# Hybrid encoder layer: recurrent states from side-by-side halves, queries stored under the scores, and products of ones during the first weight loads

**Profile.** How to read it: one execution, slowest core, us unless ns; L and a number is a source line. 1 busy time by engine, 2 the same in 40 slices (tenths; PEclk the granted TensorE clock), 3 DMA queues, 4 the chain that set the end, 5 groups by cost and what they waited for, 6 DMA issues and landing times.

```text
span 353.3 us, 4834 instructions; the slowest of 8 cores (350.6 to 353.3 us)
## 1 busy us (share of the span) xinstructions
PE 335.1 (95%) x1868; PEld 285.8 (81%) x1868; DVE 255.0 (72%) x309; ACT 231.2 (65%) x328; POOL 9.7 (3%) x11
## 2 busy tenths in 40 slices
PE   1599999999999999999999999999999999999992
PEld 1599989997888888897998888887778888888881
DVE  1544899777779864666589658596897997887743
ACT  3568778876278624445678286756689977797713
POOL 0000000000000018000000000000000000000000
PEclk9999999999999999999999999999999999999997
DMA  7998995449630030747999979977999999999601
GB/s 158 300 333 287 295 299 170 119 135 278 188 114 1 1 104 17 182 138 180 259 310 296 307 249 267 314 240 204 308 329 334 330 330 336 344 333 333 211 0 59
DMA packets 13526, 79.42 MB, mean 225 GB/s; under 512 B 1632, under 2 KB 1856, under 8 KB 5440
## 3 DMA queue, kind: packets, MB, share of 16 engines
q1 hardware_dynamic: 13360, 79.10, 73.0%
q10 hardware_dynamic: 144, 0.02, 0.0%
HBM read 78.59 MB, written 0.52 MB: 224 GB/s over the span
## 4 chain that ended last, share of the span: by engine, by line
PE 94%; DMA 3%; ACT 1%; DVE 0%; SPq 0%; issue 0%; DVEq 0%; ACTq 0%
PE ps L1445 29%; PE ps L1447 28%; PE ps L1446 28%; PE ps L1609 3%; DMA w_raw<-wk_in 3%; PE ps L1666 1%; PE ps L1501 1%; PE ps L1670 1%; PE ps L1505 1%; PE ps L1489 1%; PE ps L1644 1%; PE ps L1657 0%; PE ps L1481 0%; SPq L550 0%; SPq L549 0%
## 5 line engine op out<-in xcount | busy, mean ns | idle before, releaser
L1018 DVE TENSOR_TENSOR w_raw_lo<-w_raw,w_hi 128x2048 fp32r<-128x2048 f32 x61 | 137.4, 2285 | 13.5 <-ACT w_hi L615 13.4
L615 ACT ACTIVATE w_hi<-w_raw 128x2048 fp32r<-128x2048 f32 x62 | 116.6, 1907 | 9.1 <-DMA w_raw<-w_in 9.0
L1445 PE MATMUL ps<-w_hi,a_hi 128*128 128x512 f32 (+1 forms) x232 | 92.5, 399 | 11.3 <-DVE w_raw_lo L1136 11.0
L1446 PE MATMUL ps<-w_raw_lo,a_hi 128*128 128x512 f32 (+1 forms) x232 | 90.5, 390 | 0.0
L1445 PEld LDWEIGHTS ps<-w_hi,a_hi 128*128 128x128 f32 x232 | 44.6, 192 | 21.7 <-issue 9.1
L1447 PE MATMUL ps<-w_hi,own_x_lo 128*128 128x512 f32 (+2 forms) x136 | 52.9, 389 | 0.0
L1446 PEld LDWEIGHTS ps<-w_raw_lo,a_hi 128*128 128x128 f32 x232 | 44.8, 193 | 8.3
L1447 PE MATMUL ps<-w_hi,a_lo 128*128 128x512 f32 x96 | 37.7, 393 | 0.0
L1445 PE MATMUL ps<-w_hi,xt_hi 128*128 128x272 f32 x112 | 33.8, 302 | 0.0
L1447 PE MATMUL ps<-w_hi,xt_raw_lo 128*128 128x272 f32 x112 | 31.9, 285 | 0.0
L1446 PE MATMUL ps<-w_raw_lo,xt_hi 128*128 128x272 f32 x112 | 31.9, 285 | 0.0
(11 more groups left out here) (217 smaller groups left out, 535.6 us busy)
## 6 DMA issues: line engine op xcount, KB each, us to landing
w_raw<-w_in SPq DMA_DIRECT2D x62, 1024.0 KB, 11.7
xt_raw<-xt_in SPq DMA_DIRECT2D x7, 512.0 KB, 6.5
xr_raw<-xr_in SPq DMA_DIRECT2D x7, 512.0 KB, 10.6
w_raw<-wk_in SPq DMA_DIRECT2D x3, 528.0 KB, 11.8
mem_raw<-mem_in SPq DMA_DIRECT2D x1, 1024.0 KB, 5.5
w_raw<-wk_in SPq DMA_DIRECT2D x2, 264.0 KB, 6.2
own_x<-xt_in SPq DMA_DIRECT2D x2, 256.0 KB, 5.0
h<-x_in SPq DMA_DIRECT2D x1, 512.0 KB, 11.7
```

The source lines that it names most:

```text
L615: return A.activation(dst, src, ACT.Copy, scale=scale)
L1018: V.tensor_tensor(lo_of(u), raw_of(u), hi_of(u).bitcast(F32), ALU.subtract).then_inc(w_lo_ready, 1)
L1445: T.matmul(dst, a_hi, b_hi, start=start, stop=False)
L1446: T.matmul(dst, a_hi, b_lo, start=False, stop=False)
```

**Old kernel.**

| | before |
|---|---|
| time, median of 3 runs (range) | 354.63 us (354.43 to 354.67) |
| time of the profiled execution | 355.09 us |
| its span on the slowest core | 353.3 us |
| TensorE (PE) busy | 335.1 us, 95% |
| VectorE (DVE) busy | 255.0 us, 72% |
| ScalarE (ACT) busy | 231.2 us, 65% |
| waits of PE named by a releaser | 11.0 us in 3 waits, all for the first key weights |
| chain that ended last | PE 94%, DMA 3%, ACT 1% |

**Task.**

```python
def gla_group(q, k, v, g_lr, w_gate, b_gate):
    ...
    attn = jnp.where(lower, a_lo, a_up)
    intra = jnp.einsum('bhnij,bhnjv->bhniv', attn, vc)
    contrib = jnp.einsum('bhnjk,bhnjv->bhnkv', kc * jnp.exp(b_last - bcum), vc)
    decay = jnp.moveaxis(jnp.exp(b_last[:, :, :, 0, :]), 2, 0)[..., None]
    s_prev = carry_states(decay, jnp.moveaxis(contrib, 2, 0))
    inter = jnp.einsum('bhnik,bhnkv->bhniv', qc * eb, s_prev)
    return from_chunks(intra + inter).astype(v.dtype)

def reference(x, mem, ...):
    ...
    h = h + parallel_mixer(rmsnorm(h, norm_mix_g[l]), ...)
    h = h + cross_attention(rmsnorm(h, norm_x_g[l]), rmsnorm(mem, norm_mem_g[l]), ...)
    h = h + squared_relu_mlp(rmsnorm(h, norm_ffn_g[l]), ffn_w1[l], ffn_w2[l])
    return rmsnorm(h, final_norm_g)
```

**Modification.** Before, a head pair's state takes three products per slice, each with 128 stationary columns (two heads) and 256 moving ones. Now the stationary side holds one head's 64 high columns beside its 64 low ones, and the moving side holds the head's 128 low and 128 high weight columns: one product per head and slice, whose useful quarters ScalarE and VectorE move and add (`first_state`). The buffer `vs` holds a chunk's values in 64 partitions and the state in the other 64; the queries are copied into the parts of `at` that lie beside the chunk's scores, which are zero between chunks. So one product over 128 partitions gives a chunk's output, where before there was one for the scores of both chunks and one per chunk for the query and state. TensorE also multiplies a tile of ones: 18 times at the start, and 7, 4 and 1 times ahead of its wait for the key weights of slices 1, 2 and 3. These results are read by nothing.

```diff
+ONES_BEFORE = {1: 7, 2: 4, 3: 1}
...
-            tt_hi = sb("tt_hi", [P, KT, 512], F32R, r1)
-            tt_lo = sb("tt_lo", [P, KT, 512], F32R, r1)
+            tt = sb("tt", [P, KT, 2 * HEADS, 2, DK], F32R, r1)
...
-                ret_t = sb("ret_t", [P, 6, P], F32, mixer)
+                ret_t = sb("ret_t", [P, 4, P], F32, mixer)
                 at = sb("at", [P, 2 * HEADS, P], F32, mixer)
-                v_own = sb("v_own", [P, D], F32, mixer)
-                state = sb("state", [P, 2, 4, DV], F32, mixer)
+                vs = sb("vs", [P, 2, D], F32, mixer)
...
-        def two_banks(bank):
-
-
-            return ps[:, bank:bank + 2, 0:2 * P].rearrange("p a (b c) -> p b a c", b=2)
+        def two_banks(bank, col=0, rows=slice(0, P)):
+
+
+            return ps[rows, bank:bank + 2, col:col + 2 * P].rearrange("p a (b c) -> p b a c", b=2)
+
+        def state_part(rows, bank, e):
+
+            return ps[rows, bank:bank + 2, :].rearrange("p b (a e c) -> p (b a) e c", a=2, e=2)[:, :, e, :]
+
+        def place_queries(g, turned, move):
+
+            for r in range(2):
+                for e in range(2):
+                    there, cols = slice((1 - e) * DK, (2 - e) * DK), slice(e * CHUNK, (e + 1) * CHUNK)
+                    dst = at[there, g * HEADS:(g + 1) * HEADS, cols].rearrange("p (b a) c -> p b a c", b=2)[:, :, r, :]
+                    last = move(dst, turned(r)[:, :, cols])
+            return last
...
-                copy(tt_hi[:, f, :], ps[:, T_BANK[f % 3], :], gains[:, G_MIX + f:G_MIX + f + 1]).then_inc(t_hi_ready, 1)
+                copy(tt[:, f, :, 0, :], heads(ps[:, T_BANK[f % 3], :], 2 * HEADS), gains[:, G_MIX + f:G_MIX + f + 1]).then_inc(t_hi_ready, 1)
...
-            act.wait_ge(proj_done, U_VG - U_Q + 1)
-            copy(v_own[:, 0:512], ps[:, 2, :], rstd[:, 0:1]).then_inc(v_ready, 1)
+            act.wait_ge(at_zeroed, 1)
+            act.wait_ge(gla_t_ready, 1)
+            place_queries(0, lambda r: gla_t[r * DK:(r + 1) * DK, 0:2, :], copy).then_inc(gla_q_ready, 1)
+
+            def values_of(g, bank):
+
+                act.wait_ge(proj_done, U_VG - U_Q + 1 + g)
+                for e in range(2):
+                    rows = slice(e * CHUNK, (e + 1) * CHUNK)
+                    last = copy(vs[rows, e, g * 512:(g + 1) * 512], ps[rows, bank, :], rstd[rows, 0:1])
+                last.then_inc(v_ready, 1)
+
+            values_of(0, 2)
...
-                for r in range(2):
-                    rows = slice(r * DK, (r + 1) * DK)
-                    last = copy(state[rows, 0, 2 * g:2 * g + 2, :],
-                                ps[rows, bank, :].rearrange("p (b c) -> p b c", b=2)[:, :, r * DV:(r + 1) * DV])
-                last.then_inc(s_ready, 1)
-
-            state_of(0, 7)
+                copy(heads(vs[DK:P, 0, g * 512:(g + 1) * 512]), state_part(slice(0, DK), bank, 1)).then_inc(s_moved, 1)
+
+            state_of(0, 0)
             split_to(U_MK + 2)
-            act.wait_ge(proj_done, U_VG - U_Q + 2)
-            copy(v_own[:, 512:D], ps[:, 5, :], rstd[:, 0:1]).then_inc(v_ready, 1)
+            values_of(1, 5)
             state_of(1, 2)
             split_to(U_MK + 4)
...
+            dve.wait_ge(at_zeroed, 1)
             dve.wait_ge(ret_turned, 1)
             V.tensor_copy(ret_t[:, 0:4, :], ps[:, 0, :].rearrange("p (b t) -> p b t", b=4))
-            V.tensor_copy(ret_t[:, 4:6, :], ps[:, 1, 0:2 * P].rearrange("p (b t) -> p b t", b=2)).then_inc(ret_t_ready, 1)
-
-            dve.wait_ge(at_zeroed, 1)
+            place_queries(1, lambda r: ps[r * DK:(r + 1) * DK, 1, 0:2 * P].rearrange("p (b t) -> p b t", b=2), V.tensor_copy).then_inc(ret_t_ready, 1)
+
             dve.wait_ge(score_done, 1)
 
             def masked(c):
                 return mixer_table(c, P).bitcast(U32).unsqueeze(1).unsqueeze(1).broadcast_to([P, 2, 2, P])
 
-            def at_of(g):
-                return at[:, g * HEADS:(g + 1) * HEADS, :].rearrange("p (b a) c -> p b a c", b=2)
-
-            chain.done(V.copy_predicated(at_of(0), masked(C_CUM), two_banks(LOW_BANK)))
-            V.copy_predicated(at_of(0), masked(C_SUFC), two_banks(UP_BANK))
-            V.tensor_tensor(at_of(1), two_banks(RET_BANK), by_rows(mixer_table(C_DM, HEADS * P)), ALU.mult).then_inc(at_ready, 1)
+            def at_of(g, rows=slice(0, P)):
+                return at[rows, g * HEADS:(g + 1) * HEADS, :].rearrange("p (b a) c -> p b a c", b=2)
+
+            dve.wait_ge(gla_q_ready, 1)
+            chain.done(V.copy_predicated(at_of(0), masked(C_CUM), two_banks(SCORE_BANK)))
+            V.copy_predicated(at_of(0), masked(C_SUFC), two_banks(SCORE_BANK, 2 * P))
+            for e in range(2):
+                own = slice(e * CHUNK, (e + 1) * CHUNK)
+                last = V.tensor_tensor(at_of(1, own)[:, :, :, own], two_banks(RET_BANK, 0, own)[:, :, :, own],
+                                       by_rows(mixer_table(C_DM, HEADS * P)[own, :])[:, :, :, own], ALU.mult)
+            last.then_inc(at_ready, 1)
...
-            lo_to(U_MK + 2)
+
+            def first_state(g, bank):
+
+                whole = heads(vs[DK:P, 0, g * 512:(g + 1) * 512])
+                dve.wait_ge(s_moved, g + 1)
+                chain.done(V.tensor_tensor(whole, whole, state_part(slice(0, DK), bank, 0), ALU.add))
+                V.tensor_tensor(whole, whole, state_part(slice(DK, P), bank, 1), ALU.add).then_inc(s_ready, 1)
 
             def second_state(g, bank):
 
                 dve.wait_ge(contrib_done, g + 1)
                 dve.wait_ge(s_ready, g + 1)
-                for b in range(2):
-                    d = dec[:, b:b + 1] if g == 0 else consts[:, C_RDEC + b:C_RDEC + b + 1]
-                    for r in range(2):
-                        rows, c = slice(r * DK, (r + 1) * DK), b * 2 * DV + r * DV
-                        last = V.scalar_tensor_tensor(state[rows, 1, 2 * g + b, :], state[rows, 0, 2 * g + b, :], d[rows, :],
-                                                      ps[rows, bank, c:c + DV], ALU.mult, ALU.add)
+                for hd in range(HEADS):
+                    c = slice(g * 512 + hd * DV, g * 512 + (hd + 1) * DV)
+                    d = dec[:, hd:hd + 1] if g == 0 else consts[:, C_RDEC + hd:C_RDEC + hd + 1]
+                    last = V.scalar_tensor_tensor(vs[0:DK, 1, c], vs[DK:P, 0, c], d[DK:P, :], ps[DK:P, bank, hd * DV:(hd + 1) * DV],
+                                                  ALU.mult, ALU.add)
                 last.then_inc(s1_ready, 1)
 
-            second_state(0, 3)
+            first_state(0, 0)
+            lo_to(U_MK + 2)
+            second_state(0, 7)
+            first_state(1, 2)
             second_state(1, 4)
             lo_to(U_MK + 4)
...
+            def products_of_ones(count):
+
+                for _ in range(count):
+                    T.matmul(ps[:, PROJ_BANK, 0:P], ones[:, :], ones[:, :], start=True, stop=True)
+
+
             def keys(n, kts):
 
                 _, hi, lo = xt_slot(n)
                 for kt in kts:
                     if n == 0:
+                        products_of_ones(ONES_BEFORE.get(kt, 0))
...
+            products_of_ones(18)
...
-                for b in range(2):
-                    last = T.matmul(ps[:, 7, b:b + 1], la_own[:, b * P:(b + 1) * P], consts[:, C_FIRST:C_FIRST + 1], start=True, stop=True)
+                for hd in range(HEADS):
+                    last = T.matmul(ps[DK:P, 7, hd:hd + 1], la_own[:, hd * DK:(hd + 1) * DK], consts[:, C_FIRST:C_FIRST + 1],
+                                    start=True, stop=True)
...
+            def both_parts(u, c):
+
+                low = RAW_SLOT[u] * UNIT + KEY_PAD + c
+                high = RAW_COLS + HI_SLOT[u] * UNIT + KEY_PAD + c
+                return bass.AP(w_parts, low, [[RAW_COLS + HI_COLS, P], [high - low, 2], [1, DV]])
+
             def states(g, u, bank):
 
-                for b in range(2):
+                for hd in range(HEADS):
+                    dst = ps[:, bank + hd // 2, hd % 2 * 2 * DV:(hd % 2 + 1) * 2 * DV]
                     for kt in range(KT):
-                        c, w = slice((2 * g + b) * P, (2 * g + b + 1) * P), kt % HALF_KT * HB + b * 2 * DV
-                        v = u + kt // HALF_KT
-                        last = three(ps[:, bank, b * 2 * DV:(b + 1) * 2 * DV], tt_hi[:, kt, c], tt_lo[:, kt, c],
-                                     hi_of(v)[:, w:w + 2 * DV], lo_of(v)[:, w:w + 2 * DV], kt == 0, kt == KT - 1)
+                        parts = both_parts(u + kt // HALF_KT, kt % HALF_KT * HB + hd * DV)
+                        last = T.matmul(dst, tt[:, kt, g * HEADS + hd, :, :].rearrange("p e c -> p (e c)"), parts,
+                                        start=kt == 0, stop=kt == KT - 1)
                 last.then_inc(s_done, 1)
 
             def contributions(g, bank):
 
                 src = gla_o[:, 4, :] if g == 0 else ret_o[:, 3, :]
-                for b in range(2):
-                    c = g * 512 + b * 2 * DV
```

(46 more changed lines are left out.)

**Effect.** Change in run time: -1.1%.

| | before | after |
|---|---|---|
| median, runs made together | 354.54 us | 351.19 us (350.3 to 351.65) |
| ratio | | 0.9894, 95% interval 0.9877 to 0.9911 |
| span of the slowest core, profiled | 353.3 us | 349.8 us |
| spans of the eight cores | 350.6 to 353.3 us | 344.2 to 349.8 us |

The account below looks back on a forecast made before the run. The prediction took TensorE, busy 95% of the span, to bound the kernel. States 3.9 + outputs 2.7 + clock 1.1 - small additions 0.2 = 7.5 us gained, giving 347.2 us, range 345.0 to 350.2 us.

Parts of the forecast that it names:

- at most some tenths: Mixer: waiting expected from the longer ScalarE and VectorE chain, with contributions, a memory key and first outputs lying between.
- move along: Weight loads: they wait for TensorE's own progress in most places, so they were expected to come earlier with it.
- a little may be lost: Weight loads: possible loss where they do not wait for TensorE's own progress; no size given.
- States: Mixer, two head groups: 32 products instead of 48, 3.87 us a group instead of 5.80, giving back 3.9 us.
- Outputs: Mixer, eight heads: two products at about 0.40 us replace three at 0.74 us a head, giving 2.7 us.
- The clock at the start: First own products, 14.30 to 17.73 us: ones raise the clock earlier, 1.6 us less, counted as 1.1 us.
- the pause: Start of the kernel: the 3.38 us pause before 12.19 us may lower the clock again.
- the decay columns: Small additions: four decay columns for two, together with the finer evictions, cost about 0.2 us.

**Why the prediction was wrong.**

**The main cause.** The prediction forecast a gain of 7.5 us and said that TensorE would wait "at most some tenths" in the mixer. The kernel gained 3.35 us. The rest was lost at one point: on four of the eight cores TensorE stood still for 2.4 to 3.2 us before the third memory key. It waited for a 0.43 us VectorE operation that frees a PSUM bank and that stood behind the split of a weight unit, whose load is released when TensorE has finished the states of the second head group. On the slowest core that load took 7.80 us, its two splits 1.92 and 2.29 us; there, and on no other of the four, the granted clock was 0.50 for a while behind the wait, and sixteen products cost 1.5 us more. With that unit's splits moved behind the evictions of the first two memory keys, the kernel took 346.38 us, 4.8 us less, and the wait was gone on every core. The same move in the kernel before changed nothing (354.37 against 354.41 us), so the cost was brought about by the change.

**The step that failed** is the search for new waits. The prediction followed only the chain that the diff touches (copy, two additions, second state) and found enough products between. That was nearly right: no wait of TensorE for a second state is named, and the only wait near it is 0.3 us for a ScalarE copy into `vs` ahead of a contribution, on one core. It then took the weight loads to "move along" with TensorE; it allowed that "a little may be lost" and put nothing for it in the sum. The release does move along, but load and splits get no shorter: from the release to the freed bank it took 12.5 us on the slowest core and 9.4 us on an early one. TensorE's own work from the release (the end of the second group's states) to the third memory key took 13.5 us before, with 6.18 us of outputs in it, and 9.2 us now, with 1.89 us.

The slack could have been read from the kernel before, but not from its slowest core. There the load took 5.9 us, and the low part of the first key was stored 2.9 us ahead of the third key (166.03 against 168.88 us). On cores 1, 4 and 6 the same load took 7.1 to 7.7 us, and the low part came only 1.1 to 1.7 us ahead; on the other five, with 5.0 to 5.9 us, it was 2.9 to 3.8 us. Take 4.3 us out of this stretch, and a core with a long load waits 2.6 to 3.2 us, as measured (2.4 to 3.2 us).

**The load's length** decides which cores wait. In each two neighbouring cores of the changed kernel, the one that released its load first, by each core's own count of time, got it in 4.71 to 5.25 us, and the other in 7.0 to 7.80 us. Core 3 moved nothing for over 2 us behind its release, while core 2 moved 459 GB/s between 152 and 154 us of its own time. The Trainium skill, "HBM Reference", section "Specifications (TRN2)", says that the two cores of a domain share its bandwidth, about 358 GB/s each when both stream. That two neighbours compete would fit the trace, though the shares there were far from equal, and the trace doesn't show that the two windows were one moment. No run had a core load alone, so the reason for the 7.80 us stays open; that it is the cores with a long load that wait is shown.

**States: right.** 3.9 us were forecast and the rows give 3.7. A product whose moving columns come from two far-apart places ran at 3.94 us / 32 = 0.123 us, the spacing of a contiguous one.

**Outputs: mechanism right, size too small.** 2.7 us were forecast and 4.3 us measured. The two new products of a head were put at 0.40 us and took 0.24, which is 1.3 us over eight heads; and the three old ones took 0.77 us in the mean of eight heads where two heads had been read as 0.74, another 0.3 us. Before, each head changed from full-array products to 64 by 64 ones and back; now all have the same shape, 128 by 64. The Trainium skill, "TensorEngine Tiling (Array Packing)", section "Key Properties", states that changing the tiling mode drains the engine. The rows would fit this: six records a head took 0.77 us (0.129 each), four take 0.24 (0.059 each). But the eight 64 by 64 records of a contribution, in a row and all of one shape, took 1.01 us (0.126 each), so the shape by itself may matter as much as its change. No run separated these two and the number of records, and the cause of the larger gain stays open.

**The clock at the start: too large.** 1.1 us were forecast. The ones raised the clock before the first own product on all eight cores (0.12 us each, where they had cost 0.22). The profile's granted clock reads 1.00 here even where products take 0.22 us, so this level is read off their spacing. Two things took most of the gain back.

- Only the one product of ones ahead of slice 3 had been charged, at 0.2 us. The twelve own products of slices 2 and 3 save about 1.0 us at the faster clock on the slowest core (1.63 us against twelve at 0.22, 2.64), but five products of ones stand ahead of them (0.81 + 0.14 us), 0.95 us where the weights are there by then. Taking away just those five didn't help (351.15 us): in the mean of the cores the stretch from slice 1 to the next tile became 0.2 us shorter, and the weights then set the pace.
- The prediction named the pause as what might lower the clock again, and it did, on some cores. With the ones alone added to the old kernel, the granted clock fell to 0.50 behind the pause on two cores of eight, and these were the slowest two, so the core that decides the time kept least of the gain. In the changed kernel it fell to 0.57 on core 3.

The ones alone, added to the old kernel, gave 0.55 us (ratio 0.9984, interval 0.9969 to 0.9999). Taken out of the kernel with the later split, they were missed by 0.53 us, with overlapping intervals.

**The sum as measured** on the slowest core: 3.7 + 4.3 + 0.5 for the ones - 0.2 for the decay columns (0.34 to 0.56 us) = 8.3 us; less the wait of 3.2 and the 1.5 us of the slower clock behind it, 3.6 us are left, against the measured 3.35. The 0.5 us is a difference of medians, the other terms are read from one execution, so the agreement is no closer than some tenths. With the wait removed by the later split the kernel gained 8.45 us (354.83 to 346.38).

**What to carry to other kernels.**

When TensorE's stream is shortened, list every operation of the other engines that it waits for in that stretch, and check not their own length but what stands ahead of them in their engine's program, above all a wait for a load whose release is tied to TensorE's own progress. Such a chain gets no shorter with TensorE's work, and the work removed between its release and its use is slack removed. Count slack on every core, with the longest load of any: the slowest core before had 2.9 us of it, another core 1.1 us. And expect that a wait of 2 to 3 us may bring a slower clock behind it on some cores; the slowest of eight is then likely to be one of them.

**What was not expected of the hardware.**

- A wait of 3.2 us cost 4.7: 0.8 us after work resumed the spacing rose from 0.12 to 0.21 us, and it stayed there for 3.4 us, with a granted clock of 0.50. A third of the cost falls on work behind the wait.
- It doesn't follow every such wait. Of the four cores that waited 2.4 to 3.2 us in the changed kernel one lost clock; without the ones, three of the four that waited 1.9 to 3.1 us; without the last five of them, three that waited 2.1 to 2.8 us did, and one that waited 3.1 us did not.
- Two neighbouring cores that release a 1 MB load 0.2 to 1.8 us apart, by their own counts, see it land in about 5 and 7 to 8 us.
- Products of fp32 over 128 by 128 ones (two records each) cost 0.20 us apiece at the 2.4 GHz level (8 records in 0.81 us); as fillers they cost nothing in a pause, and their full length directly ahead of work whose weights are there.
